# Encoder layer on eight cores: a tile's projections in the order v, k, q instead of k, q, v

### Which function is being tuned?

```
h = _rmsnorm(x, norm1_g) * (1 + scale) + shift
z = h @ w_in
u_a, u_g, q, k, v, f = jnp.split(z, [...], axis=-1)
u = u_a * jax.nn.sigmoid(u_g)                 # feeds a depthwise convolution
q = _rmsnorm(q.reshape(b, t, 8, 64), q_norm_g)
k = _rmsnorm(k.reshape(b, t, 8, 64), k_norm_g)
v = v.reshape(b, t, 8, 64)
logf = jax.nn.log_sigmoid(f + b_f)
...                                           # attention, convolution, output projection, FFN
```

### What was edited?

TensorE computes v of a tile first, and the wait for the two banks of k and q stands behind it. ScalarE copies v out at the head of the tile's norms instead of at their end. No instruction is added or removed.

```diff
@@ scalar_program
                     R = rows(i)
-                    head_square(i, 1)
-                    head_root(i, 1)
-                    head_square(i, 0)
-                    head_root(i, 0)
                     e.wait_ge(*at("v_ps", i))
                     if i > 0:
                         e.wait_ge(*at("v_out", i - 1))
                         e.wait_ge(*at("pool.V", i - 1))
                     e.copy(out=vout[0:R], in_=bank(4)[0:R]).then_inc(*sig("vout", i))
+                    head_square(i, 1)
+                    head_root(i, 1)
+                    head_square(i, 0)
+                    head_root(i, 0)
                     if s > 4:
                         heads_q(i - 1)
@@ tensor_program, qkv
-            e.wait_ge(*(at("qn", i - 2) if c >= 2 else at("u", j, c + 2)))
-            for qk in (1, 0):
-                for kc in range(8):
-                    m = mm(bank(2 * (i % 2) + qk)[0:R], hv[:, kc], w_qk[:, kc, 512 * qk:512 * qk + 512], kc == 0, kc == 7)
-                m.then_inc(*sig(("q_ps", "k_ps")[qk], i))
             if c == 0 and 0 < j < 4:
                 e.wait_ge(*at("rstd_act.ln", 4 * j + 4))
             elif i > 0:
                 e.wait_ge(*at("vout", i - 1))
             for kc in range(8):
                 m = mm(bank(4)[0:R], hv[:, kc], w_v[:, kc], kc == 0, kc == 7)
             m.then_inc(*sig("v_ps", i))
+            e.wait_ge(*(at("qn", i - 2) if c >= 2 else at("u", j, c + 2)))
+            for qk in (1, 0):
+                for kc in range(8):
+                    m = mm(bank(2 * (i % 2) + qk)[0:R], hv[:, kc], w_qk[:, kc, 512 * qk:512 * qk + 512], kc == 0, kc == 7)
+                m.then_inc(*sig(("q_ps", "k_ps")[qk], i))
```

### What does the profiler show before the change?

How to read it: one execution, slowest core, us unless ns; L and a number is a source line. 1 busy time by engine, 2 the same in 40 slices (tenths; PEclk the granted TensorE clock), 3 DMA queues, 4 the chain that set the end, 5 groups by cost and what they waited for, 6 DMA issues and landing times.

```text
span 1184.0 us, 20882 instructions; the slowest of 8 cores (1179.3 to 1184.0 us)
## 1 busy us (share of the span) xinstructions
PE 995.8 (84%) x7400; PEld 501.9 (42%) x7400; DVE 426.4 (36%) x800; ACT 442.4 (37%) x779; POOL 186.9 (16%) x271
## 2 busy tenths in 40 slices
PE   0467868797488797877689888999999999999998
PEld 0223334344244343433345564444444444444453
DVE  2565555564233424344425653122112112111111
ACT  2235656555255667575824563111111111100000
POOL 2225344424422222221100000000000000000000
PEclk9979889898699697979779998999999999999999
DMA  9873121101947564642398120196222110333311
GB/s 283 294 232 107 54 90 54 45 36 74 113 87 147 113 138 99 124 79 29 50 220 309 72 81 1 37 166 114 45 44 42 37 36 1 99 123 125 125 59 58
DMA packets 55253, 119.77 MB, mean 101 GB/s; under 512 B 20976, under 2 KB 29680, under 8 KB 51056
## 3 DMA queue, kind: packets, MB, share of 16 engines
q1 hardware_dynamic: 47376, 77.95, 21.1%
q0 software_dynamic: 7200, 36.29, 17.7%
q10 hardware_dynamic: 576, 4.19, 1.1%
HBM read 118.78 MB, written 26.33 MB: 123 GB/s over the span
## 4 chain that ended last, share of the span: by engine, by line
PE 61%; ACT 14%; DVE 10%; issue 8%; DMA 4%; POOL 2%; SPq 1%; ACTq 1%; DVEq 0%; POOLq 0%
PE ps L1167 60%; DVE arena L808 2%; ACT arena L623 2%; ACT arena L719 2%; DVE arena L956 2%; ACT arena L659 1%; ACT arena L752 1%; DMA arena<-xt 1%; DMA arena<-w_qk 1%; DVE arena L847 1%; ACT arena L755 1%; DMA arena<-w_ada 1%; SPq L382 1%; ACT arena L605 1%; ACT arena L668 1%
## 5 line engine op out<-in xcount | busy, mean ns | idle before, releaser
L1167 PE MATMUL ps<-arena 128*128 128x512 bf16 (+10 forms) x7064 | 974.1, 310 | 169.3 <-ACT arena L719 39.6
L1167 PEld LDWEIGHTS ps<-arena 128*128 128x128 bf16 (+3 forms) x7064 | 479.2, 105 | 654.8 <-issue 304.7
L719 ACT ACTIVATE arena<-ps 128x1024 bf16<-128x1024 f32 (+1 forms) x160 | 140.2, 893 | 98.1 <-PE ps L1167 96.8
L1140 DVE TENSOR_TENSOR arena<-ps,arena 128x512 bf16<-128x512 f32 (+1 forms) x110 | 63.7, 596 | 242.8 <-PE ps L1167 242.6
L780 ACT ACTIVATE arena<-ps 128x512 f32<-128x512 f32 (+1 forms) x110 | 57.4, 522 | 249.8 <-PE ps L1167 249.0
L1159 DVE SCALAR_TENSOR_TENSOR arena<-ps,arena 128x512 f32<-128x512 f32 x32 | 23.9, 751 | 127.7 <-PE ps L1167 117.2
L623 ACT ACTIVATE arena<-arena 128x128 bf16<-128x128 f32 x112 | 46.1, 482 | 60.6 <-DVE arena L808 60.6
L574 POOL DMA_DIRECT2D arena<-w_gu x11 | 5.8, 531 | 377.5 <-PE ps L1167 377.5
L808 DVE TENSOR_TENSOR arena<-arena 128x1024 f32<-128x1024 f32 (+1 forms) x34 | 43.2, 1270 | 43.9 <-ACT arena L616 43.9
L465 POOL TENSOR_TENSOR arena<-arena 128x512 f32<-128x512 f32 (+1 forms) x34 | 35.5, 1043 | 97.6 <-ACT arena L671 97.6
L815 DVE TENSOR_SCALAR arena<-arena 128x128 bf16<-128x128 f32 x112 | 35.0, 375 | 3.8 <-DVE arena L808 0.9
(11 more groups left out here) (113 smaller groups left out, 505.9 us busy)
## 6 DMA issues: line engine op xcount, KB each, us to landing
arena<-xt SPq DMA_DIRECT2D x32, 512.0 KB, 13.8
arena<-w_gu POOLq DMA_DIRECT2D x11, 1024.0 KB, 8.5
arena<-arena SPq DMA_DIRECT2D x256, 33.8 KB, 3.5
arena<-w_ada POOLq DMA_DIRECT2D x16, 512.0 KB, 6.8
x_scratch<-arena SPq DMA_DIRECT2D x16, 512.0 KB, 4.6
arena<-x_scratch SPq DMA_DIRECT2D x16, 512.0 KB, 7.6
yp<-arena SPq DMA_DIRECT2D x32, 256.0 KB, 2.0
arena<-w_ada ACTq DMA_DIRECT2D x4, 1024.0 KB, 15.5
```

What stands on the lines that cost most here:

```text
L719: e.activation(out=PT[n % 3][:, 0:w], in_=bank(pair(n), 1024)[:, 0:w], func=AF.Exp).then_inc(*sig("pt", n))
L1140: e.tensor_tensor(out=hid[:, f, t0:t0 + n], in0=bank(bank_of("up", f, ci))[:, 0:n], in1=sil[k % 2][:, 0:n], op=ALU.mult).then_inc(*sig("hi ...
L1167: return e.matmul(out=out, lhsT=lhsT, rhs=rhs, start=start, stop=stop, skip_group_check=True)
```

### How fast was the old version?

| | before |
|---|---|
| time, median of 3 runs | 1184.93 us (1184.5 to 1184.96) |
| profiled execution: its own time / its span | 1185.52 us / 1184.0 us |
| spans of the 8 cores | 1179.3 to 1184.0 us |
| busy share of the span, TensorE / VectorE / ScalarE / GpSimd | 84% / 36% / 37% / 16% |
| mean granted TensorE clock, profiled core | 0.925 |

### What was expected?

A loop over ScalarE, VectorE and GpSimd, not TensorE, was taken to set the projection stage's pace. Terms 1.1 + 0 + 1.3 + 0 + 1.1 + 1 to 1.5 made about 5 us slower: 1190.0 us, range 1185.5 to 1194.

### Faster or slower?

The kernel now needs 1.6% more time.

| | before | after |
|---|---|---|
| time, median | 1184.95 us (1184.5 to 1185.64) | 1202.05 us (1201.32 to 1206.15) |
| ratio to before, 95% interval | | 1.0157 (1.0142 to 1.0172) |
| profiled execution: its own time / slowest span | | 1201.32 / 1199.8 us |
| first load of the convolution's taps (end of the projection stage), median of the 8 cores | 302.96 us | 321.81 us |
| from there to the end of the span, median of the 8 cores | 877.3 us | 875.5 us |

The change makes the kernel 17.1 us slower, and the two last lines of the table say where: the projection stage ends 18.9 us later, and the rest of the kernel takes 1.8 us less. So only the projection stage has to be explained.

The account below looks back on a forecast made before the run.

Parts of the forecast that it names:

- Group 3 has no modulate_lo; the copy only changes places, so nothing.: Projection stage, group 3: with no modulate_lo ahead of it, the copy of v only changes places and adds nothing.
- The copy between modulate_lo and the square of k: ScalarE, groups 0 to 2: copy adds about 0.5 us in three tiles each, counted as 1.1 to 1.3 us a group.
- Tile 16, 1.1 us, for v ahead of k on TensorE: Tile 16, square of k waits for TensorE: v first costs 1.9 us, less 0.8 us of idle filled, 1.1 us.
- Nothing won at the end of group 2, 1.3 us won at the end of group 1: Group ends: v no longer waits for the copy; group 2's transposes wait for kT, group 1 wins about 1.3 us.
- A lower clock behind a longer idle: Group ends: after longer idle TensorE may resume at a lower clock; 1 us added for two groups.
- Nothing behind the stage takes it up: After the projection stage: no loss is recovered, since the convolution's loads start when tile 16 is done.

### Why was the prediction wrong?

The prediction was 1190.0 us, in a range of 1185.5 to 1194 us; the kernel takes 1202.05 us. The direction was right, the size was not: 5 us slower were forecast, 17.1 us were measured.

**The main cause.** The copied v has one buffer. With the copy at the head of a tile's norms, it must wait until v of the tile before has been stored and cast out of that buffer. Six copies (tiles 1, 7, 11, 13, 14 and 15) wait 16.1 us for the store in the trace of the changed kernel, and those six tiles delay the stage by 13.5 us. With a second buffer for v, and the order of all work as in the changed kernel, the kernel takes 1190.84 us: 11.2 us come back, by the ratios to before 1.06% or 12.6 us.

**The step that failed.** The prediction charged the copy only where ScalarE does modulate_lo ahead of it, and said of the rest: "Group 3 has no modulate_lo; the copy only changes places, so nothing." In that group tiles 13, 14 and 15 add 4.8 us, and tiles 1, 7 and 11, which it did not charge either, add 8.7 us. ScalarE's work is indeed the same in another order there. But the copy's two further waits, for the store and the cast of the tile before, stand in the diff, and they were not priced. In the old place they were free: the store of tile 12 left at 267.13 us and the next copy came at 272.07 us. In the new place the copy would have come at 266.96 us, where the next square of k stood, before that store was issued. Both rows were in the trace of before. The prediction looked at what the copy delays, and not at what the copy itself waits for once it is early. Where a modulate_lo stands ahead of the copy (tiles 2 to 6 and 8 to 10), or the u steps (tile 12), the store has landed by the time the copy comes; in tiles 1, 7, 11, 13, 14 and 15, where the prediction counted nothing, no such work stands between.

**The copy between modulate_lo and the square of k, about 0.5 us in each such tile.** Right: tiles 3, 4, 6 and 10 add 0.48 to 0.76 us each (tile 8 differs from core to core), and tiles 5 and 9 add nothing, as they should where the shorter tail of the tile before gives the 0.5 us back. With two buffers, moving the copy behind the square of k, into ScalarE's wait for VectorE's sum, took the time from 1190.84 to 1187.80 us, and the 3.3 us that tiles 1 to 11 had added were gone; forecast were 3.3 to 3.9 us.

**Tile 16, 1.1 us, for v ahead of k on TensorE.** Right in size in the trace of the changed kernel: it adds 1.03 us. But it hangs on TensorE's clock, which the sum left out of it. From ScalarE's last work on u to the square of k it takes 4.6 to 5.0 us on the six cores of the changed kernel where these products start at a granted clock of 0.50, and 2.97 us on the two where they start at 1.00; before it took 3.1 to 3.5 us on six cores at 0.50, and 2.09 us on one at 1.00. With two buffers seven of eight cores are at 1.00, and tile 16 adds nothing (-0.5 us). The 1.9 us for v stands in no row that the prediction names; the row of 30 products in 6.05 us gives 1.6 us for eight. No run isolates this term.

**Nothing won at the end of group 2, 1.3 us won at the end of group 1.** The first is right: the transposes there wait for kT and not for v. The second does not show on most cores: behind the end of group 1, tile 8 adds about nothing on three cores, 0.6 us on one and 1.5 us on two, and only on two does it win, 1.1 us. Before the change these two had a granted clock of 0.72 in the 12 us ahead of that end: v took 3.57 us on the core that the prediction had read, also at 0.72, and 1.89 us on a core at 1.00. The three cores that lose have a granted clock of 0.57 to 0.81 in the four microseconds behind that end, where all had 1.00 before.

**A lower clock behind a longer idle, 1 us for two groups.** The mechanism is right, and it strikes some cores only. From the end of group 2 the granted clock of the slowest core is 0.91 over 18.2 us, where it was 1.00 before; the two levels are 1.2 and 2.4 GHz, and a mean of 0.91 is a stretch with some of it at the lower one. On the five cores with the lower clock tile 12 adds 2.5 to 2.7 us, on the three at 1.00 it adds 0.9 us: about 1.7 us for this group end alone. With two buffers TensorE's wait ahead of these transposes is 0.9 us in place of 2.8 us, and all eight cores stay at 1.00, so this cost goes away with the second buffer as well.

**Nothing behind the stage takes it up.** Nearly right: the stage ends 18.9 us later, and the rest is 1.8 us shorter.

With the buffer's wait taken away, the stage ends 5.0 us later than before, the sum that was forecast. That the two agree so well is partly luck. Of the 5.0 us, 0.7 us stand already at tile 0, tiles 1 to 11 add the 3.3 us of the copy, and 1.4 us in tile 12 are a wait for the shared gate buffer, which the changed kernel does not have; the forecast's 1.3 us won, 1.1 us of tile 16 and 1 us or more of the clock do not show in that trace. So the copy's own price held, and one term, worth about 12 us, was missing.

**The order on TensorE is not the main cause.** With the copy alone moved and TensorE left in the order k, q, v the kernel takes 1205.86 us, no less than with the whole change: the same 16 us of waits for the store, and 10.1 us in which the copy waits for v.

**The wait was of two readers.** With the store of v issued ahead of that of k the time is still 1200.05 us, since GpSimd's cast, which stands in its order behind the normed k, holds the buffer nearly as long (13.0 us of waits). The Trainium skill, in "DMA: Bandwidth & Descriptors", section "Anatomy of one DMA — SWDGE (gpsimd) path", gives about 2.0 us as the fixed cost of one DMA on that path, whatever its size. The stores here go out through SyncE's queue, and in the trace of the changed kernel the 16 stores of v took 2.2 us from issue to landing (median; 3.2 us at most): the same order of size on another path.

### What carries over to other kernels?

When an operation moves earlier, price the waits that it brings with it as well as the work that it delays: for each semaphore in front of it, find in the trace when the event comes and when the operation would now stand. A write into a single buffer waits for the buffer's slowest reader, here a store that the queue issues behind another one and a cast that stands behind other work; all readers must be early, or a second buffer is needed. The Trainium skill says in "DMA: Bandwidth & Descriptors", section "Rules for kernel authors", to issue a DMA early and wait for it late; this change left the issue late and moved the wait to the front, and the trace shows the 16.1 us of waits that follow. Issuing the store early was not enough here: 13.0 us of waits stayed, for the cast.

### What was not expected of the hardware?

TensorE's clock did not answer alike on all cores. Behind the same wait of 2.79 us at the end of group 2, the next four microseconds were at a granted clock of 1.00 on cores 1 and 6, and at 0.57 or 0.58 on cores 2 to 5, though the program gives every core the same products ahead of the wait. Why the cores differ was not found. Of the profile: a wait is put down to the one releaser that came last, so that taking away the named wait (the store, 16.1 us) mostly brought out the second one (the cast, 13.0 us).
